# Decode cache laid apart: latent part by keys, rotary part with its dimensions on partitions

**Profile.** One profiled execution on the slowest core, in us unless ns is written; L12 is line 12 of the kernel. 1 busy time (PEld: TensorE's weight loads), 2 busy tenths in 40 slices (PEclk: granted clock), 3 DMA queues, 4 the chain that ended last, 5 costly groups with the idle time before them and its releaser, 6 DMA issues.

```text
span 2454.9 us, 40090 instructions
## 1 busy us (share of the span) xinstructions
PE 2403.7 (98%) x15520; PEld 2178.6 (89%) x15520; DVE 843.1 (34%) x1893; ACT 802.9 (33%) x1634; POOL 835.4 (34%) x442
## 2 busy tenths in 40 slices
PE   8999999999999999999999999999999999999998
PEld 8999988986556899998889999888999879999987
DVE  4232200586431432331044232104466644332201
ACT  5223212514332532232253222224322344222222
POOL 3333333230221243333324333332344223333332
PEclk9999999999998999999999999999999999999999
DMA  3222222231541222222222222221211332222322
GB/s 123 81 86 77 94 85 78 69 116 52 164 139 47 70 85 83 85 85 86 83 72 86 79 85 87 85 86 60 90 61 52 132 100 81 84 85 77 94 80 87
DMA packets 65689, 211.91 MB, mean 86 GB/s; under 512 B 8380, under 2 KB 17085, under 8 KB 65310
## 3 DMA queue, kind: packets, MB, share of 16 engines
q1 hardware_dynamic: 62494, 199.70, 26.2%
q0 software_dynamic: 3072, 10.49, 1.5%
HBM read 202.34 MB, written 7.82 MB: 86 GB/s over the span
## 4 chain that ended last, share of the span: by engine, by line
PE 88%; DVE 5%; ACT 3%; issue 1%; DMA 1%; POOL 1%; SPq 0%; DVEq 0%; ACTq 0%; POOLq 0%
PE psum L1717 18%; PE psum L1718 18%; PE psum L1719 18%; PE psum L1849 7%; PE psum L1850 7%; PE psum L1851 7%; PE psum L1842 2%; PE psum L1843 2%; PE psum L2119 1%; PE psum L2056 1%; PE psum L2201 1%; PE psum L2038 1%; ACT y L623 1%; DVE y L1151 1%; PE psum L1992 1%
## 5 line engine op out<-in xcount | busy, mean ns | idle before, releaser
L1008 POOL TENSOR_TENSOR w_lo<-raw,w_hi 128x1024 fp32r<-128x1024 f32 (+1 forms) x317 | 760.2, 2401 | 1372.6 <-ACT w_hi L609 1372.5
L1717 PE MATMUL psum<-x_hi,w_hi 128*128 128x320 f32 (+1 forms) x3312 | 986.2, 298 | 0.2
L1719 PE MATMUL psum<-x_hi,w_lo 128*128 128x320 f32 (+1 forms) x3312 | 981.2, 296 | 0.0
L1718 PE MATMUL psum<-x_lo,w_hi 128*128 128x320 f32 (+1 forms) x3312 | 981.2, 296 | 0.0
L1717 PEld LDWEIGHTS psum<-x_hi,w_hi 128*128 128x128 f32 x3312 | 629.9, 190 | 4.3 <-issue 1.8
L1718 PEld LDWEIGHTS psum<-x_lo,w_hi 128*128 128x128 f32 x3312 | 629.8, 190 | 0.2
L1719 PEld LDWEIGHTS psum<-x_hi,w_lo 128*128 128x128 f32 x3312 | 629.7, 190 | 0.0
L609 ACT ACTIVATE w_hi<-raw 128x1024 fp32r<-128x1024 f32 (+1 forms) x323 | 339.9, 1054 | 833.7 <-DMA raw<-ffn_out 377.1
L1229 DVE TENSOR_TENSOR work<-psum,r_pre 128x256 f32<-128x256 f32 (+1 forms) x352 | 160.5, 458 | 657.7 <-PE psum L1719 655.2
L1849 PE MATMUL psum<-w_hi,gu_hi 128*128 128x512 f32 x704 | 275.0, 391 | 0.6
L1850 PE MATMUL psum<-w_hi,gu_lo 128*128 128x512 f32 x704 | 274.1, 389 | 0.0
(11 more groups left out here) (278 smaller groups left out, 2164.6 us busy)
## 6 DMA issues: line engine op xcount, KB each, us to landing
raw<-ffn_in SPq DMA_DIRECT2D x176, 512.0 KB, 3.6
raw<-ffn_out SPq DMA_DIRECT2D x88, 512.0 KB, 3.6
raw<-gla_in SPq DMA_DIRECT2D x25, 512.0 KB, 3.6
cache<-cache SPq DMA_DIRECT2D x64, 160.0 KB, 2.8
cache<-cache_r POOLq DMA_DIRECT2D x64, 160.0 KB, 2.9
raw<-mla_wo SPq DMA_DIRECT2D x8, 512.0 KB, 3.6
raw<-gla_wo SPq DMA_DIRECT2D x8, 512.0 KB, 3.6
st_s<-state_gla SPq DMA_DIRECT2D x8, 512.0 KB, 5.9
```

Of the source, the lines that this page charges most:

```text
L1008: pool.tensor_tensor(w_lo[slot][:, 0:w], raw[slot][:, 0:w], w_hi[slot][:, 0:w].bitcast(F32), ALU.subtract).then_inc(s_lo, 1)
L1717: pe.matmul(out, wh, xh, start=start, stop=False)
L1718: pe.matmul(out, wh, xl, start=False, stop=False)
L1719: return pe.matmul(out, wl, xh, start=False, stop=stop)
```

**Timings so far.**

| What | Value |
|---|---|
| Median of three runs | 2453.18 us |
| The profiled execution's own time / its span | 2456.59 us / 2454.9 us |
| TensorE matmul busy, whole span | 2403.7 us (98%) |
| VectorE, ScalarE, GpSimd busy | 34%, 33%, 34% |
| Granted TensorE clock, mean | 0.993 |
| TensorE busy between 662 and 692 us | 28.44 of 30 us |
| DMA busy share between 662 and 692 us | 0.60, 176 GB/s |
| Page loads by SyncE and by GpSimd | 64 each, 160.0 KB each |

**Task.**

```python
past_ckv = cache_ckv[page_table].reshape(B, -1, MLA_KV_LORA)   # 8 x 2048 x 256
past_kpe = cache_kpe[page_table].reshape(B, -1, MLA_ROPE)      # 8 x 2048 x 64
all_ckv = jnp.concatenate([past_ckv, c_kv], axis=1)
all_kpe = jnp.concatenate([past_kpe, k_pe], axis=1)
q_lat = jnp.einsum('bthd,rhd->bthr', q_nope, w_uk)
s = (jnp.einsum('bthr,bkr->bhtk', q_lat, all_ckv)
     + jnp.einsum('bthd,bkd->bhtk', q_pe, all_kpe)) * MLA_SCALE
p = jax.nn.softmax(jnp.where(causal, s, -jnp.inf), axis=-1)
o_lat = jnp.einsum('bhtk,bkr->bthr', p, all_ckv)
```

**Modification.** The inputs are laid out as two arrays: `cache` holds the latent part alone (160 pages of 128 keys x 256), `cache_pt` the rotary part turned (160 pages of 64 dimensions x 128 keys). In SBUF each group has first the four latent parts, then two blocks of 128 keys in which the 64 dimensions of an even page stand on partitions 0 to 63 and those of an odd page on partitions 64 to 127. Every page is now fetched by two transfers, one of 128 rows of 1 KB and one of 64 rows of 512 B. The two rotary transposes of a group and their eviction are gone, and the rotary score products read the cache rows directly.

```diff
--- before.py
+++ after.py
@@ -166,9 +166,9 @@
         r_kv = sb("r_kv", [P, TOK], offset=aux_at)
 
         C_W = PAGES * (KV_LORA + ROPE) * 4
-        cache = [sb(f"cache{i}", [P, PAGES, KV_LORA + ROPE], offset=g_at + i * C_W) for i in range(CACHES)]
+        cache = [sb(f"cache{i}", [P, GROUPS, 4 * (KV_LORA + ROPE)], offset=g_at + i * C_W) for i in range(CACHES)]
         assert CACHES * C_W <= kv_at - g_at + 3 * KT * W4
-        c_t = [sb(f"c_t{i}", [P, 5, KEYS // 2], offset=ct_at + i * 10 * KEYS) for i in range(C_TS)]
+        c_t = [sb(f"c_t{i}", [P, KT, KEYS], offset=ct_at + i * 10 * KEYS) for i in range(C_TS)]
         assert ct_at + C_TS * 10 * KEYS <= spare_at and 8 * DEC_BATCH * QR <= 4 * SLOT_W
         uv_f = sb("uv_f", [P, KT, HEADS * VD], offset=g_at)
         o_at = g_at + KT * HEADS * VD * 4
@@ -420,8 +420,12 @@
 
         def page_part(b, pg, c0, n):
 
-            c = c0 + ROPE * (pg % 2)
-            return cache[b % CACHES][:, pg, c:c + n]
+            c = pg % 4 * KV_LORA + c0
+            return cache[b % CACHES][:, pg // 4, c:c + n]
+
+        def rotary_part(b, g):
+
+            return cache[b % CACHES][:, g, 4 * KV_LORA:].rearrange("p (i t) -> p i t", t=PAGE)
 
         def load_pages(eng, u0, landed, odd):
 
@@ -451,8 +455,11 @@
                         with eng.Fori(0, 2) as i:
                             page = eng.value_load(table[0:1, bass.ds(PAGES * b + 4 * g + odd + 2 * i, 1)], min_val=0,
                                                   max_val=N_POOL - 1)
-                            eng.dma_start(cache[b % CACHES][:, 4 * g + odd + 2 * i, :],
-                                          io["cache_r" if odd else "cache"][page]).then_inc(landed[bp % (CACHES // 2)][g], 16)
+                            eng.dma_start(cache[b % CACHES][:, g, 0:4 * KV_LORA].rearrange(
+                                "p (a c) -> p a c", c=KV_LORA)[:, odd + 2 * i, :],
+                                          io["cache"][page]).then_inc(landed[bp % (CACHES // 2)][g], 16)
+                            eng.dma_start(rotary_part(b, g)[ROPE * odd:ROPE * odd + ROPE, i, :],
+                                          io["cache_pt"][page]).then_inc(landed[bp % (CACHES // 2)][g], 16)
 
         done = []
         for st, kind in enumerate(stages):
@@ -847,15 +854,10 @@
 
 
                 def pages(x):
-                    for j in (1, 2):
-                        act.wait_ge(s_tr, 3 * x + j + 1)
-                        if x >= C_TS and j == 1:
-                            act.wait_ge(s_score, 2 * (x // 2 - 1))
-                        if j == 1:
-                            act.activation(c_t[x % C_TS][:, 2:4, :].rearrange("p a t -> p (a t)"), bank[5],
-                                           ACT.Copy).then_inc(s_cta, 1)
-                        else:
-                            act.activation(c_t[x % C_TS][:, 4, :], bank[6][:, 0:KEYS // 2], ACT.Copy).then_inc(s_cta, 1)
+                    act.wait_ge(s_tr, 2 * x + 2)
+                    if x >= C_TS:
+                        act.wait_ge(s_score, 2 * (x // 2 - 1))
+                    act.activation(c_t[x % C_TS][:, 1, :], bank[5], ACT.Copy).then_inc(s_cta, 1)
 
                 for bp in range(PAIRS):
                     x0, x1 = 2 * GROUPS * bp, 2 * GROUPS * (bp + 1)
@@ -1427,10 +1429,10 @@
 
 
                 def pages(x):
-                    dve.wait_ge(s_tr, 3 * x + 1)
+                    dve.wait_ge(s_tr, 2 * x + 1)
                     if x >= C_TS:
                         dve.wait_ge(s_score, 2 * (x // 2 - 1))
-                    dve.tensor_copy(c_t[x % C_TS][:, 0:2, :].rearrange("p a t -> p (a t)"), bank[4]).then_inc(s_ctv, 1)
+                    dve.tensor_copy(c_t[x % C_TS][:, 0, :], bank[4]).then_inc(s_ctv, 1)
 
                 dve.wait_ge(s_rowt, 1)
                 dve.tensor_copy(rows[:, :], bank[7][0:NEW, 0:KV_LORA]).then_inc(s_rows, 1)
@@ -2027,40 +2029,34 @@
 
                 def transpose_pages(x):
                     b, g = batch_of(x)
-                    pe.wait_ge(s_cache[b % CACHES // 2][g], 32 * SP_PAGES * (b // CACHES + 1))
-                    pe.wait_ge(s_cache_p[b % CACHES // 2][g], 32 * (4 - SP_PAGES) * (b // CACHES + 1))
-                    for j in range(3):
+                    pe.wait_ge(s_cache[b % CACHES // 2][g], 64 * SP_PAGES * (b // CACHES + 1))
+                    pe.wait_ge(s_cache_p[b % CACHES // 2][g], 64 * (4 - SP_PAGES) * (b // CACHES + 1))
+                    for j in range(KT):
                         if x >= 1:
 
-                            pe.wait_ge(*((s_ctv, x) if j == 0 else (s_cta, 2 * x - 2 + j)))
-                        if j < 2:
-                            for p in range(4):
-                                last = pe.transpose(bank[4 + j][:, p * P:(p + 1) * P],
-                                                    page_part(b, 4 * g + p, j * P, P), ident[:, :])
-                        else:
-                            for i in range(2):
-                                last = pe.transpose(bank[6][:, i * P:(i + 1) * P],
-                                                    cache[b % CACHES][:, 4 * g + 2 * i:4 * g + 2 * i + 2, :].rearrange(
-                                                        "p a c -> p (a c)")[:, KV_LORA:KV_LORA + 2 * ROPE], ident[:, :])
+                            pe.wait_ge((s_ctv, s_cta)[j], x)
+                        for p in range(4):
+                            last = pe.transpose(bank[4 + j][:, p * P:(p + 1) * P],
+                                                page_part(b, 4 * g + p, j * P, P), ident[:, :])
                         last.then_inc(s_tr, 1)
 
                 def group_scores(step):
                     bp, g = step // GROUPS, step % GROUPS
                     pe.wait_ge(s_ctv, 2 * (step + 1))
-                    pe.wait_ge(s_cta, 4 * (step + 1))
+                    pe.wait_ge(s_cta, 2 * (step + 1))
                     for j in range(4):
                         for e in range(2):
                             b, x = 2 * bp + e, 2 * step + e
                             out = psum[QR * e:QR * e + QR, g, :]
                             if j < KT:
                                 last = pe.matmul(out, q_lat[:, j, b, :],
-                                                 c_t[x % C_TS][:, 2 * j:2 * j + 2, :].rearrange("p a t -> p (a t)"),
+                                                 c_t[x % C_TS][:, j, :],
                                                  start=j == 0, stop=False)
                             else:
                                 r = j - KT
                                 last = pe.matmul(out.rearrange("p (i r t) -> p i r t", r=2, t=P)[:, :, r, :],
                                                  q_pes[:, r, b, :],
-                                                 c_t[x % C_TS][:, 4, :].rearrange("p (i t) -> p i t", t=P),
+                                                 rotary_part(b, g),
                                                  start=False, stop=r == 1)
                             if j == 3:
                                 last.then_inc(s_score, 1)
@@ -2344,8 +2340,8 @@
         "mla_uv_f": uv.reshape(KT, P, HEADS * VD).transpose(1, 0, 2),
         "mla_wo": out_tiles(a["mla_w_o"][0]),
         "mla_g": np.concatenate([a["mla_g_q"][0], a["mla_g_kv"][0]]).reshape(QT + KT, P).T,
-        "cache": np.concatenate([a["cache_ckv"][0], a["cache_kpe"][0]], 2),
-        "cache_r": np.concatenate([a["cache_kpe"][0], a["cache_ckv"][0]], 2),
+        "cache": a["cache_ckv"][0],
+        "cache_pt": a["cache_kpe"][0].transpose(0, 2, 1),
         "page_table": a["page_table"].reshape(1, -1),
         "ident": np.eye(P, dtype=np.float32),
         "rope_tab": rotary_tables(),
```

**Outcome.** The kernel needs nearly the same time, 0.24% more.

The change makes the kernel slightly slower. The median is 2460.09 us (20 runs, 2451.31 to 2463.2) beside 2453.31 us for the kernel before (20 runs); the ratio is 1.0024, 95% interval [1.0016, 1.0032], or about 5.9 us by the ratio (0.0024 x 2453); the medians lie 6.8 us apart. The profiled execution has a span of 2457.6 us at a mean granted clock of 0.993.

The account below looks back on a forecast made before the run. TensorE was taken to bound the stage. Of a 9.0 us ceiling about 4.5 us would come back; likeliest a 4 us gain, partly eaten by late loads in the fourth pair, gave 2450 us, range 2444 to 2466 us.

Parts of the forecast that it names:

- TensorE bounds the stage, the loads run ahead of it: In the stage of page loads and transposes, TensorE is nearly always busy; removing 64 rotary transposes saves at most 9.0 us.
- the size of the pass: Page-load loop on the issuing queues: a second transfer, 0.35 us on SyncE or 0.54 us on GpSimd, makes 1.52 us 2.0 to 2.1.
- the slack that was to cover it: GpSimd's 9.90 us pause before the last pair's loads covers 16 passes lengthened by 0.6 us, keeping loads just ahead of TensorE.
- The price of being late: Late page loads in the fourth pair eat part of the likeliest 4 us gain, about 1 us, leaving 2450 us.
- The gain: On TensorE, about 16 rotary pairs followed by score products or weighted sums give back 0.28 us each, together about 4.5 us.
- The way to the other side: Page loads: a pass lengthened by 1.1 us to about 2.6 us delays the last group's transposes some 22 us, for about 2476 us.
- DMA engines partly idle: The smaller rows of the rotary transfers cost DMA time too, but the queues leave the DMA engines partly idle; no size given.

**Why the prediction was wrong.**

The main cause of the slowdown is the loop that issues the page loads. With a second transfer in it, a pass takes 2.25 us on SyncE (2.22 us on GpSimd) instead of about 1.52 us, and the loads of the third and fourth pair of sequences reach TensorE late. Writing out that loop, with the same transfers and the same products, brought the pass to 1.73 us and the kernel from 2460.09 us to 2447.55 us (ratios to the kernel before, run beside each: 1.0024 and 0.9982). With the rotary block folded behind the page's latent rows, so that one transfer brings both and the rotary transposes still stay away, the pass took 1.55 us and the loss was gone too (ratio 0.9988). The other way round, splitting each page load in two in the otherwise untouched kernel was enough to put 3.03 us of waiting into TensorE's last pair, though the time itself moved by little (ratio 1.0011 [1.0, 1.0022]).

- **"TensorE bounds the stage, the loads run ahead of it": right before the change, wrong after it.** The step that failed is the size of the pass, and with it the slack that was to cover it. The pass was forecast at 2.0 to 2.1 us, from 1.52 us plus 0.35 us for SyncE or 0.54 us for GpSimd and some register work. The second transfer added about 0.7 us on both queues: on SyncE 0.52 us for the transfer itself (64 rows, where the 128-row one takes 0.35 us), on GpSimd 0.53 us, the rest in register work and gaps around it. The forecast further said that the pause of 9.90 us before the last pair's loads covers 16 passes lengthened by 0.6 us. About 1 us of those 9.90 us is the gap that stands before every pass, 16 passes at 0.7 us more need 11.2 us, and the passes of the earlier pairs lengthen too: in the changed kernel no pause is left, and SyncE's last load moved from 719.9 to 748.9 us. The last group's transposes start at 746.73 us in the kernel before:

```profile
746.73 1.09 PE L2038 MATMUL psum<-ident,cache 128*128 128x128 f32 x8
```

With 54 passes from 626 us and 2.9 us to landing, the loads keep up as long as a pass takes no more than (746.73 - 2.9 - 626) / 54 = 2.18 us, an estimate from the trace of the kernel before. The forecast of 2.0 to 2.1 us lay just under it, the 2.25 us just over it. In the changed kernel the chain that ended last runs along SyncE's last load (start, us, engine and line):

```profile
748.33 0.35 SPq L458
748.90 2.12 DMA cache<-cache_pt
751.07 0.67 PE psum L2039 x4
```

- **The price of being late was put too low.** The forecast took off about 1 us for late loads, in the fourth pair alone, and nothing for the clock. TensorE waited 3.30 us and 1.91 us for loads, 5.2 us together. After the first wait it was granted half the clock (0.50, the 1.2 GHz level) until about 720.5 us, which cost 1.29 us in the transposes and 1.09 us in the score products. In the fourth pair the 16 transposes of the probabilities took 3.59 us instead of 2.66 us, at a mean clock of 0.60 between 760.6 and 764.8 us. Together that is 5.2 + 3.3 = 8.5 us, which accounts for the 8.7 us between the changed kernel and the kernel with one transfer per page (130.91 and 122.18 us over the stage). That the last 0.93 us of it come from the late loads is not shown: the kernel before lost 0.64 us in the same transposes, with no load late. The Trainium skill, "TensorE: Matmul & The Clock Gate", section "HAM oscillation — how this bites in real kernels", describes matmuls that start cold after a wait for a transfer. The trace agrees for the wait of 3.30 us, with the 0.50 above; behind the wait of 1.91 us the clock stayed at 1.00 (750 to 756 us).
- **The gain was right in kind and too large in size.** From the rotary transposes taken off TensorE, about 4.5 us were expected, from 16 places at 0.28 us, and none where one group's transposes follow another's because VectorE's eviction limits them. The second half held: the wait on that eviction grew from 0.27 to 0.48 us. In the other places the turned group reaches its score products 0.22 us sooner (0.99 us instead of 1.21 us from the last transposes' start, 681.95 to 683.16 us before), and a pair is shortened by 0.88 us. Over the stage that is about 3.3 us: 0.88 + 0.88 + 0.87 us for the first three pairs and 0.7 us for the last, where the 0.64 us that the kernel before lost at a low clock in the same transposes of the probabilities (3.30 us instead of 2.66 us) are taken off.

```profile
683.16 1.94 PE L2056 MATMUL psum<-c_t,q_lat 128*64 128x512 f32 x8
```

- **The way to the other side was named rightly, but priced too far out.** Loads that come late were told with a pass lengthened by 1.1 us, to 2.6 us, for about 2476 us. The pass of 2.25 us, 0.7 us longer, was already past the break-even of about 2.18 us estimated above, and the time came out between the forecast of 2450 us and that one. That it lies within the stated range (2444 to 2466 us) is owed to the width of the range: a gain was forecast, and the loads were to stay ahead.
- **DMA engines partly idle: right.** Their busy share in the late stretch is 0.48 to 0.57, and a transfer lands 2.4 us after issue (2.9 us for the larger one before). The Trainium skill, "DMA: Bandwidth & Descriptors", section "Rules for kernel authors", advises to coalesce many small transfers into one large one; the run with one transfer per page bears that out here (ratio 0.9988 instead of 1.0024), though what it saved was issue time on the queues. The time of the DMA engines hardly differs: between 580 and 755 us the packets of the two queues that carry the loads took 42.3% of it with one transfer and 43.6% in the changed kernel.

What stays open is how much the two kernels without late loads gain over the kernel before, and how much of the difference between them (0.9988 and 0.9982, medians 2452.51 and 2447.55 us) is real. Their intervals overlap, and their stage lengths are equal (122.18 and 122.16 us, beside 126.12 us before).

**What to carry to other kernels.**

A load loop on a queue has a period, and it is worth comparing with the period of the consumer: here 16 passes of 2.25 us (36.0 us) against 32.3 us of TensorE's work per pair. It can be estimated before anything is run: 16 passes at the forecast 2.0 to 2.1 us are 32.0 to 33.6 us, beside 33.18 us per pair in the kernel before, so little or nothing was left for a pass longer than forecast. When a transfer is split in two, price the whole pass (page lookup, registers, both issues), since a queue can be the limit while the DMA engines stand half idle and its own DMA instructions fill only 0.87 of 2.25 us. If the split is wanted for what it takes off TensorE, shorten the loop around it or keep it to one transfer per page by folding the small part onto the same rows.

**What the runs showed of the hardware.**

- On SyncE's queue the smaller transfer was the slower one to issue: 0.52 us (median) for 64 rows of 512 B against 0.35 us for 128 rows of 1 KB. Cut by columns instead, 128 rows each, the median of both transfers together was 0.35 us. On GpSimd both kinds took 0.53 to 0.57 us.
- The loop, with the register work that it brings, cost about half a microsecond per pass: 2.22 us with a loop of two passes, 1.73 us written out, for the same two transfers on GpSimd.
- The same work after this stage ran at different clocks in different executions: the 32 products with the value weights took 3.76 us in the trace with the loop written out (granted clock 1.00) and 7.06 us in the changed kernel's (0.61 between 773 and 783 us), 6.64 us before the change. Such a difference, 3.3 us, may be part of the spread of some 9 us between runs of one kernel (not shown), and a difference of a few microseconds between two single traces should be read with it in mind.
